# Second FFN's downward product in seven half-size block products, accumulated in x's transposed layout

**Profiler page.** How to read it: one execution, slowest core, us unless ns; L and a number is a source line. 1 busy time by engine, 2 the same in 40 slices (tenths; PEclk the granted TensorE clock), 3 DMA queues, 4 the chain that set the end, 5 groups by cost and what they waited for, 6 DMA issues and landing times.

```text
span 1081.4 us, 16277 instructions
## 1 busy us (share of the span) xinstructions
PE 1068.1 (99%) x6068; PEld 911.0 (84%) x6068; DVE 693.9 (64%) x1057; ACT 501.4 (46%) x834; POOL 42.3 (4%) x76
## 2 busy tenths in 40 slices
PE   8999999999999999999999999999999999999998
PEld 5788888888888889888778777789999999988886
DVE  5745555555653557886786676678776676684343
ACT  6422223232222235776796676358544444541322
POOL 1000000000000001111111011000000000000000
PEclk9999999999999999999999999999999999999999
DMA  9877888885573542397799577246786676232221
GB/s 342 245 244 261 272 289 289 270 297 160 164 237 115 184 140 75 90 220 156 196 184 197 125 146 166 72 126 155 184 216 179 169 198 189 75 108 98 88 98 78
DMA packets 209197, 191.84 MB, mean 177 GB/s; under 512 B 7676, under 2 KB 183916, under 8 KB 207084
## 3 DMA queue, kind: packets, MB, share of 16 engines
q1 hardware_dynamic: 201392, 146.59, 46.0%
q0 software_dynamic: 7424, 44.04, 16.2%
q10 hardware_dynamic: 316, 0.32, 0.1%
HBM read 186.74 MB, written 44.04 MB: 213 GB/s over the span
## 4 chain that ended last, share of the span: by engine, by line
PE 93%; ACT 2%; DVE 2%; issue 1%; DMA 1%; POOL 0%; ACTq 0%; POOLq 0%; DVEq 0%
PE bank L908 28%; PE bank L910 28%; PE bank L909 28%; PE bank L1274 1%; PE bank L1246 1%; PE bank L919 1%; PE bank L1222 1%; PE bank L1223 1%; PE bank L1309 1%; PE bank L958 1%; PE bank L951 1%; DMA k_hh_a<-k_hh_a 1%; ACT tmp_b L1827 0%; ACT w_hi L1450 0%; PE bank L1224 0%
## 5 line engine op out<-in xcount | busy, mean ns | idle before, releaser
L908 PE MATMUL bank<-h_hi,w_hi 128*128 128x512 f32 (+1 forms) x592 | 230.5, 389 | 0.0
L909 PE MATMUL bank<-h_lo,w_hi 128*128 128x512 f32 (+1 forms) x592 | 223.5, 377 | 0.0
L910 PE MATMUL bank<-h_hi,w_lo 128*128 128x512 f32 (+1 forms) x592 | 223.4, 377 | 0.0
L1957 DVE TENSOR_TENSOR w_lo<-w_raw,w_hi 128x1024 fp32r<-128x1024 f32 x97 | 118.7, 1225 | 153.8 <-ACT w_hi L1450 153.2
L1450 ACT ACTIVATE w_hi<-w_raw 128x1024 fp32r<-128x1024 f32 x97 | 102.5, 1057 | 202.0 <-PE bank L910 199.0
L908 PEld LDWEIGHTS bank<-h_hi,w_hi 128*128 128x128 f32 x592 | 111.8, 189 | 24.5 <-issue 2.9
L909 PEld LDWEIGHTS bank<-h_lo,w_hi 128*128 128x128 f32 x592 | 111.7, 189 | 24.3 <-issue 3.1
L910 PEld LDWEIGHTS bank<-h_hi,w_lo 128*128 128x128 f32 x592 | 111.6, 189 | 22.6
L2077 DVE TENSOR_TENSOR up_lo<-up_raw,up_hi 128x1024 fp32r<-128x1024 f32 x80 | 86.6, 1086 | 21.1 <-ACT up_hi L1520 21.1
L910 PE MATMUL bank<-combo,up_lo 128*128 128x256 f32 x320 | 90.6, 283 | 0.0
L908 PE MATMUL bank<-combo,up_hi 128*128 128x256 f32 x320 | 90.5, 283 | 0.0
(11 more groups left out here) (288 smaller groups left out, 2143.2 us busy)
## 6 DMA issues: line engine op xcount, KB each, us to landing
w_sums<-in_w_ffn_up_dram POOLq DMA_DIRECT2D x24, 1280.0 KB, 8.8
ada_w<-in_w_ada_dram SPq DMA_DIRECT2D x56, 512.0 KB, 3.8
w_raw<-in_w_ffn_up_dram SPq DMA_DIRECT2D x48, 512.0 KB, 7.0
up_raw<-w_sums SPq DMA_DIRECT2D x40, 512.0 KB, 5.4
w_raw<-in_w_in_dram SPq DMA_DIRECT2D x28, 512.0 KB, 4.0
w_sums<-w_sums POOLq DMA_DIRECT2D x8, 1280.0 KB, 10.5
up_raw<-in_w_ffn_up_dram SPq DMA_DIRECT2D x20, 512.0 KB, 4.0
down_raw<-in_w_ffn_down_dram SPq DMA_DIRECT2D x20, 512.0 KB, 3.6
```

The lines of the kernel that those rows point to most:

```text
L908: mm(dst, wh, xh, start=start, stop=False, skip_group_check=skip)
L909: mm(dst, wh, xl, start=False, stop=False, skip_group_check=skip)
L910: return mm(dst, wl, xh, start=False, stop=stop, skip_group_check=skip)
L1957: v.tensor_tensor(w_lo[:, s, :], w_raw[:, r, :], w_hi[:, s, :].bitcast(F32), ALU.subtract)\
```

**Timings so far.**

| | before |
|---|---|
| median of 3 runs | 1083.86 us (1083.19 to 1085.0) |
| profiled execution, span | 1081.4 us |
| PE busy | 1068.1 us, 99% |
| PEld busy | 911.0 us, 84% |
| DVE busy | 693.9 us, 64% |
| ACT busy | 501.4 us, 46% |
| DMA | 191.84 MB, mean 177 GB/s |

**Task.**

```python
h = modulate(x, g_ffn2[l], shift[:, 2], scale[:, 2])
x = x + 0.5 * gate[:, 2][:, None, :] * swiglu(h, w_ffn2_up[l], w_ffn2_down[l])
...
return rmsnorm(x, g_final)

def swiglu(h, w_up, w_down):
    gate, up = jnp.split(h @ w_up, 2, axis=-1)
    return (jax.nn.silu(gate) * up) @ w_down
```

**Modification.** The downward product becomes one level of the seven-product scheme. The (2816 x 1024) weight is cut in four blocks of (1408 x 512), hidden in four of (1408 x 256 tokens). Each of seven products (P1, P5, P2, P6, P7, P4, P3) runs four output chunks of 128 features, each chunk 11 k-steps in three passes with the weights stationary and hidden moving, 256 columns. Four weight sums (S1 to S4) are made in DRAM (`d_sums`) by 16 GpSimd DMAs, 8 plain and 8 adding, of (704 x 512) float32 each; each waits for the one before it and for one more chunk of the second upward product. 28 weight tiles (128 x 11 x 128) are loaded and split; the sums of hidden blocks are made by VectorE in place and split for each product. Products fall in x's transposed layout, so VectorE adds each to x's blocks with the gate, or its negative, as a column per partition: 37 updates in all. The gate's way through DRAM, its multiplication into the weights and the 32 identity matmuls go. Instead 32 blocks of x are transposed by TensorE into PSUM ahead of the final norm, those of the last product at the very end. The kernel's diff, cut:

```diff
-NAT_PARTS = ((0, 2), (2, 2), (4, 1), (5, 1)) + tuple((k, 2) for k in range(6, 22, 2))
+K_HALF = FC // 2
+K_GROUPS = ((0, 4), (4, 8), (8, K_HALF))
+P1, P5, P2, P6, P7, P4, P3 = range(7)
+N_DOWN = 7 * 4
+D_RAW, D_HI = 4, 4
+SUMS_DURING = {P5: P6, P2: P7, P6: P4}
+UPDATES = ((("x12", 1), ("x21", -1), ("x22", -1)), (("x22", 1),), (("x11", 1),), (("x12", -1),), (("x22", 1),),
+           (("x21", 1),), (("x12", -1),))
...
+    return UPDATES[i] + ((("x12", -1),) if (i, n) == (P5, 3) else ())
...
+        d_raw_at = [raw_offset + 14 * KB, raw_offset + 14 * KB + 5632, raw_offset, raw_offset + 5632]
+        d_raw = [at(f"d_raw{n}", [P, K_HALF, P], F32, place) for n, place in enumerate(d_raw_at)]
+        d_lo = [at(f"d_lo{n}", [P, K_HALF, P], F32R, place) for n, place in enumerate(d_raw_at)]
+        d_hi_at = [raw_offset + 14 * KB + 2 * 5632, region + 32 * KB, region + 32 * KB + 5632, h_offset]
+        d_hi = [at(f"d_hi{n}", [P, K_HALF, P], F32R, place) for n, place in enumerate(d_hi_at)]
+        assert split_offset == raw_offset + 16 * KB
+        x_hi = [at(f"x_hi{n}", [P, K_HALF, HALF], F32R, region + (44, 0)[n] * KB) for n in range(2)]
+        x_lo = [at(f"x_lo{n}", [P, K_HALF, HALF], F32R, region + (55, 11)[n] * KB) for n in range(2)]
...
+        d_sums = nc.dram_tensor("d_sums", (4, K_HALF * P, SEQ), F32).ap()
...
+        hid11, hid12, hid21, hid22 = (hid[:, k * K_HALF:(k + 1) * K_HALF, n * HALF:(n + 1) * HALF]
+                              for k in range(2) for n in range(2))
+        moving = {P1: hid11, P5: hid11, P2: hid21, P6: hid11, P7: hid12, P4: hid21, P3: hid22}
+        t_made = {P5: 3, P6: 6, P7: 9, P4: 12}
+        bank_set = {P1: (4, 5), P2: (4, 5), P5: (0, 7), P3: (0, 7), P6: (6, 1), P7: (6, 1), P4: (6, 1)}
+        x_part = {"x11": (0, 0), "x12": (0, 1), "x21": (4, 0), "x22": (4, 1)}
+
+        def product_bank(i, n):
+
+            return half_of(bank[4], 0) if (i, n) == (P3, 3) else half_of(bank[bank_set[i][n // 2]], n % 2)
+
+        def updates(i, n):
+
+            return 3 * KC + sum(len(down_updates(m // 4, m % 4)) for m in range(4 * i + n))
+
+        def chunk_done(i, n):
+
+            last = n if (i, n) in ((P3, 2), (P3, 3)) else n | 1
+            return T_DOWN2 + 4 * i + last + 1
...
+            def down_piece(name, k_half, c_half, half):
+
+                n = down_sums[0]
+                rows = K_HALF * P // 2
+                pool.wait_ge(w_used, uses(SEVEN0 + 1 + n, 3))
+                pool.wait_ge(sums_made, 16 * (N_PIECES + n))
+                dst = d_sums[name, half * rows:(half + 1) * rows, :]
+                if c_half is None:
+                    src = d_sums[k_half, half * rows:(half + 1) * rows, :]
+                else:
+                    r0 = k_half * K_HALF * P + half * rows
+                    src = down_rows[r0:r0 + rows, c_half * SEQ:(c_half + 1) * SEQ]
+                if n // 2 % 2:
+                    ins = g.dma_start(dst, src, accum_op=ALU.add, max_dma_last_dim=2048)
+                else:
+                    ins = g.dma_start(dst, src)
+                ins.then_inc(sums_made, 16)
+                down_sums[0] += 1
+
+            for name, first, second in ((S1, (0, 1), (1, 1)), (S2, (0, 0), (S1, None)),
+                                        (S3, (0, 0), (0, 1)), (S4, (1, 0), (S2, None))):
+                for source in (first, second):
+                    for half in range(2):
+                        down_piece(name, *source, half)
...
-            with sp.Fori(0, 2) as i:
-                for n, (k0, nk) in enumerate(NAT_PARTS):
-                    load_w(len(NAT_PARTS) * i + T_DOWN2 + n, n % RAW, tile2(down_raw, n % RAW)[:, 0:nk, :],
-                           down_v[1][:, k0:k0 + nk, bass.ds(i * 512, 512)])
...
+            def load_down(t):
+
+                i, n = divmod(t, 4)
+                if t < 2:
+                    sp.wait_ge(w_used, uses(FC - 3, 3))
+                elif t < D_RAW:
+                    sp.wait_ge(w_used, uses(FC - 1, (0, 2)[t - 2]))
+                else:
+                    sp.wait_ge(w_used, T_DOWN2 + t - D_RAW + 1)
+                if i in (P1, P2, P4):
+                    k_half, c_half = {P1: (0, 0), P2: (1, 0), P4: (1, 1)}[i]
+                    k = k_half * K_HALF
+                    src = down_v[1][:, k:k + K_HALF, c_half * SEQ + n * P:c_half * SEQ + (n + 1) * P]
+                else:
+                    name = {P5: S1, P6: S2, P7: S3, P3: S4}[i]
+                    if n == 0:
+                        sp.wait_ge(sums_made, 16 * (N_PIECES + {S1: 4, S2: 8, S3: 12, S4: 16}[name]))
+                    src = d_sums[name].rearrange("(k p) n -> p k n", p=P)[:, :, n * P:(n + 1) * P]
+                sp.dma_start(d_raw[t % D_RAW][:], src).then_inc(down_in[t % D_RAW], 16)
+
+            for t in range(N_DOWN):
+                load_down(t)
...
-            def start_with_x(tb, half):
-
-                for b in range(4):
-                    mm(bank[4 * half + tb][:, b * P:(b + 1) * P], xT[:, 4 * half + b, tb * P:(tb + 1) * P], ident[:],
-                       start=b == 0, stop=False, skip_group_check=True)
...
+            def down_chunk(i, n):
+
+                dst = product_bank(i, n)
+                opens = i in (P1, P5, P6) and n % 2 == 0 or (i, n) == (P3, 3)
+                if i in (P2, P7, P4, P3):
+                    pe.wait_ge(x_upd, updates({P2: P1, P7: P6, P4: P7, P3: P5}[i], (n | 1) + 1))
+                elif i == P5 and n == 0:
+                    pe.wait_ge(hid_f32, 2 * FC)
+                if (i, n) == (P3, 3):
+                    pe.wait_ge(y_done, 1)
+                t = 4 * i + n
+                pe.wait_ge(w_lo_done, T_DOWN2 + t + 1)
+                for k in range(K_HALF):
+                    if n == 0 and k in (0, 4, 8):
+                        pe.wait_ge(hid_done, FC + 3 * i + k // 4 + 1)
+                    last = three(dst, d_hi[t % D_HI][:, k, :], d_lo[t % D_RAW][:, k, :], x_hi[i % 2][:, k, :],
+                                 x_lo[i % 2][:, k, :], opens and k == 0, k == K_HALF - 1, skip=True)
+                    if (i, n, k) == (P3, 3, 5):
+                        pe.wait_ge(x_upd, updates(P3, 3))
+                        for tb in range(2, TB):
+                            turn_out(tb, 0, range(2, 3))
+                last.then_inc(w_used, 1)
+
+            def turn_out(tb, half, chunks):
+
+                for b in chunks:
+                    last = nc.tensor.transpose(turn_place(tb, half)[:, b * P:(b + 1) * P],
+                                               xT[:, 4 * half + b, tb * P:(tb + 1) * P], ident[:])
+                last.then_inc(x_turned, 1)
...
+            for i in (P1, P5, P2, P6):
+                for n in range(4):
+                    down_chunk(i, n)
+            pe.wait_ge(x_upd, updates(P2, 4))
+            for tb in range(2):
+                turn_out(tb, 0, range(4))
+            for i in (P7, P4):
+                for n in range(4):
+                    down_chunk(i, n)
+            down_chunk(P3, 0)
+            pe.wait_ge(x_upd, updates(P4, 4))
+            for tb in range(TB):
+                turn_out(tb, 1, range(4))
+            down_chunk(P3, 1)
+            down_chunk(P3, 2)
+            pe.wait_ge(y_first, 2)
+            pe.wait_ge(x_upd, updates(P3, 2))
             for tb in range(2, TB):
...
-                def block_part(n, tb):
-
-                    t = len(NAT_PARTS) * half + T_DOWN2 + n
-                    hi, lo, slot = down_place(t)
-                    k0, nk = NAT_PARTS[n]
-                    split_ready(t)
-                    for k in range(nk):
-                        last = three(bank[4 * half + tb][:], hid2_hi(k0 + k)[:, tb * P:(tb + 1) * P],
-                                     hid2_lo[:, k0 + k, tb * P:(tb + 1) * P], tile2(hi, slot)[:, k, :],
-                                     tile2(lo, slot)[:, k, :], False, k0 + k == FC - 1, skip=True)
-                    if n == len(NAT_PARTS) - 1:
-                        last.then_inc(out_acc, 1)
-                    elif tb == TB - 1:
-                        last.then_inc(w_used, 1)
-
-                together = len(NAT_PARTS) - 3 * half
-                for n, (k0, nk) in enumerate(NAT_PARTS[0:together]):
-                    if half == 0:
-                        pe.wait_ge(hid_done, FC + k0 + nk)
-                    for tb in range(TB):
-                        block_part(n, tb)
...
+            def down_high(t):
+
+                act.wait_ge(down_in[t % D_RAW], 16 * (t // D_RAW + 2))
+                if t in (1, 2):
+                    act.wait_ge(w_used, uses(FC - 1, 2 * t - 2))
+                elif t == 3:
+                    act.wait_ge(w_used, T_DOWN2)
+                    act.wait_ge(hid_f32, 2 * FC)
+                elif t >= D_HI:
+                    act.wait_ge(w_used, T_DOWN2 + t - D_HI + 1)
+                a(d_hi[t % D_HI][:], d_raw[t % D_RAW][:], ACT.Copy).then_inc(w_hi_done, 1)
+
+            def moving_high(i, j):
+
```

(245 more changed lines are left out.)

128 lines of the change are left out of this document (17 added, 111 removed).

**Forecast.** TensorE was taken to bound the kernel where the change acts, with DMA in the upward stage deciding. A 10.7 us gain, 2 us of stalls and 1.2 us at the end gave 1076; plus 13 gave 1089 us, range 1071 to 1108.

**After the run.** The edit cost 0.89% of the run time.

The changed kernel takes 1093.42 us (median of 5, 1090.49 to 1097.28) against 1083.86 us: ratio 1.0089, 95% interval 1.0066 to 1.0112. It is slower by 9.6 us. The profiled execution spans 1091.5 us against 1081.4.

The account below looks back on a forecast made before the run.

Parts of the forecast that it names:

- a matmul gain of 10.7 us: Downward product: 528 matmuls of 512 columns, 120.0 us, become 924 of 256 columns, 109.3 us, so the path loses 10.7 us.
- 2 us of stalls: Downward stage: VectorE has 93 us of work in 109, in order behind loads; 2 us of stalls put on it.
- 1.2 us more at the end: Kernel's end: one VectorE update of 256 columns, 0.42 us, and a transpose ahead of the norm, together some 1.2 us.
- 13 us of waiting behind DMA contention: Upward stage: TensorE waits because 16 pieces share DMA queues already 68% busy with weight loads; some 13 us net of lead.
- adding DMAs that starve weight loads in the stage before: Upward stage: DMA decides; one 1.44 MB piece per chunk makes each chunk ask for more than its 10 us.
- a transfer at 6 us of all 16 engines on average: Upward stage: a piece costs up to 6.9 us at 4.8 us per MB; 6 us on average already overloads a chunk.
- likely the dearer: Upward stage: an adding piece likely costs more than a plain one; no separate size given.
- A wait of 1 to 2 us in each chunk: Upward stage: once the loads' lead is used up, TensorE waits 1 to 2 us per chunk.
- the 8 us by which it took the loads to be ahead: Upward stage: weight loads lead by some 8 us, which the pieces use up before TensorE waits.
- counting matmuls in a window: Downward product: 88 matmuls in 20 us give 0.227 us each; 338 of 256 columns in 40 us give 0.118.
- do not cancel against the transposes after: Downward stage: forecast held that identity matmuls and transposes, both 32, about cancel.
- the 1076 that the forecast had without contention: Whole kernel: matmul gain, stalls and longer end would give 1076 us, before waits from DMA contention in the upward stage.

**Why the prediction came out right, and where its terms were off.**

The forecast was 1089 us, slower than the 1083.9 of before; measured were 1093.4 us. Its terms were a matmul gain of 10.7 us, 2 us of stalls, 1.2 us more at the end, and 13 us of waiting behind DMA contention.

**The main cause: adding DMAs that starve weight loads in the stage before.** This step was right. The change rewrites the last stage, but its weight sums are made by 16 DMAs of 1.44 MB (the pieces: half of them copy, half add to what is there) during the stage before, the second FFN's upward product, where TensorE needs 1.84 MB of weights in each chunk of 9.95 us. Loads and pieces together ask for 3.28 MB a chunk, 329 GB/s. The changed kernel's stretch from 780 to 860 us moved 276. With the 16 DMAs left out the time fell by 11.7 us, from 1093.4 to 1081.8, and the upward stage went back from 209 us to 199. With every other one issued it was 1081.1: half of the transfers cost nothing, so it is a rate that is exceeded and not a delay that each transfer adds. And with all 16 issued but none adding it was 1081.7: plain copies of the same bytes let the engines move 323 GB/s, practically all that is asked for. So it is the adding half that makes the rate too low; while one was in flight the engines moved about 210 GB/s. An adding transfer took 89 us of one engine's time per MB in packets of 2 KB and 86 in packets of 4.8 KB (an earlier stage of the kernel before), a plain copy 42 in packets of 3.9 KB, so it is the adding and not the smaller packets. The forecast put a transfer at 6 us of all 16 engines on average, which holds (8.0 adding, 3.8 plain), and called the adding pieces "likely the dearer"; that without the adding the cost is gone was not foreseen.

The Trainium skill, in "DMA: Bandwidth & Descriptors", section "Queues, rings and completion order", says that each DMA engine takes turns between the queues it has work for, packet by packet. This case's trace fits that: a weight load of 512 KB landed after 5.3 us alone and after 11.3 us beside the pieces (7.9 where all of them were plain); no run here shows the order of the packets. By that rule nothing gives the urgent loads the right of way over pieces that nobody needs before the next stage.

**How the waiting came.** A wait of 1 to 2 us in each chunk was expected; that failed. The weight loads run ahead of TensorE, in three sets of buffers, and that lead bore the deficit: from 780 to 860 us TensorE was never idle though loads landed late. Then came four waits, of 0.8, 1.5, 2.9 and 2.7 us, the first at 865 us, and the longest was followed by a stretch at a lower granted clock (0.77 from 900 to 904 us). The upward stage grew by 10.3 us in the profiled execution, near the 13 of the forecast, but that is in good part luck. The 13 does not follow from the forecast's own figures: 6.8 us of loads and 6 us of a piece in a chunk of 9.95 us leave 2.8 us too much in each of 16 chunks, some 45 us, or 37 after the 8 us by which it took the loads to be ahead. That reckoning was too dark because it took shares of packet time for time used up, and beside another queue these shares rise to 1.10 in all. Bytes asked for per chunk against bytes moved is the comparison that holds.

**The gain of the matmuls was larger.** 10.7 us came from counting matmuls in a window (88 of 512 columns in 20 us, 338 of 256 in 40). With the pieces left out and the waits for updates removed, the downward stage took 115.2 us against 128.9 before, and that is still with 1.8 us of waiting. The term was 13.7 with these waits in it, not 10.7. Two steps made it too small. The 528 matmuls of 512 columns took 123.5 us in the trace, 0.234 each, and not 120.0 at 0.227: at that pace 20 us hold 85.6 of them where 88 were counted, and 40 us hold 171 where 174 were counted (from 960 us on), so the count has two or three too many whatever the length, as it takes in the matmuls that the edges of a stretch cut. And the products of x with the identity before do not cancel against the transposes after: 32 of the first took 5.3 us, 32 of the second some 3.5.

**The waits of the downward stage were larger.** 2 us were allowed because VectorE has 93 us of work in 109. The failing step is that the sum of its work was asked about and not its order. In VectorE's queue the update of x by a finished product stands behind the low part of a weight tile whose load is issued only when that same part of the product is finished: a load of 4.4 us, 1.4 us on ScalarE and 1.6 us on VectorE, against a chunk of 3.9 us on TensorE. So TensorE waited 8.2 us for updates that were ready to be done sooner, 4.6 us of it at one place, and after that wait it ran for over 4 us at half its clock. With nothing changed but the order of VectorE's instructions this stage fell from 126.1 to 115.3 us and the kernel from 1093.4 to 1085.9. The Trainium skill, in "TensorE: Matmul & The Clock Gate", section "What's actually happening", tells that the array's clock is gated by how busy it has lately been; the trace agrees, with 0.50 granted right behind the wait of 4.6 us and 1.00 beside the waits of at most 1.2 us in the same stage.

**The end.** 1.2 us were expected for an update and a transpose ahead of the norm; it is 2.1 us (7.2 against 5.1 from the end of the last product to the end of the span).

**Together.** With both costs taken away the changed kernel takes 1072.6 us, 12 us below the kernel before and 3.4 below the 1076 that the forecast had without contention. The contention gives back 11.7 us of that and the order of VectorE's queue about 9 (1081.8 to 1072.6 without pieces). Against the forecast's terms: the kernel without waits and contention came out 1.4 us lower (1072.6 against 1074), the waits of the downward stage 7.2 us higher (9.2 against 2), the contention 1.3 us lower (11.7 against 13); together 4.5 us, which is 1093.5 against 1089.

**What to carry to other kernels.**

When work is moved into DMAs "in the background" of a stage, compare bytes per step of what that stage already loads, plus the new, with the rate at saturation, and take that rate from a stretch with the same kind of transfer in flight: here some 210 GB/s while an adding DMA is in flight, at least 323 with plain copies. If TensorE has lead in its buffers, a deficit shows only after many steps, so look at the landing times and not at the waits; and if half the transfers fit, spreading them over twice the time is the first thing to try (it was not tried in a kernel that uses the sums). In an engine's in-order queue put what is ready, and what another engine waits for, ahead of what waits for a load.

**What the runs showed of the hardware that was not expected.**

- An adding DMA in DRAM lowers what all 16 engines move together to about 210 GB/s while it is in flight; a plain copy of the same size beside the same loads does not (over 300 GB/s). Its 1408 KB landed in 13.4 us against 9.6. Per MB it takes 86 to 89 us of one engine's time against 42, and that in packets of 2 KB as in packets of 4.8 KB.
- The DMA share of a stretch went above 1 (1.10) where two queues competed, so shares of two stages can't be added.
- The 16 DMAs alone in the kernel before cost 20.9 us, nearly twice the 11.7 that they cost in the changed kernel. That kernel's gate row goes through the same queue as the loads; whether this is the reason stays open.
